# Block two's value tiles in one run ahead of the attention heads, instead of between them

## What was changed

PE runs the eight value halves right after the query and key tiles, ahead of the first scores; its loop over the heads holds only scores and transposes, and the transposes of step d follow in step d itself. ACT makes the high parts of c = 18 to 24 and the four values_out ahead of the lambda exponential, and move(d - 1) stands in step d. DVE makes the low parts up to c = 24 in one loop ahead of the lambda products. The operations are the same ones in another order.

```diff
@@ tensor @@
                 pe.wait_ge(lin_free, units + QK_T + LB)
+                for v in range(len(VALUE_TILES)):
+                    value_half(v, 0)
+                    value_half(v, 1)
                 for d in range(2):
                     scores(d)
                     sb_scores(d)
...
                     if d + 2 < 8:
                         scores(d + 2)
                         sb_scores(d + 2)
-                    value_half(d // 2, d % 2)
-                    if d >= 1:
-                        att_turn(d - 1)
-                att_turn(7)
+                    att_turn(d)
@@ scalar @@
+                for v in range(len(VALUE_TILES)):
+                    for c in range(2 * (QK_T + v) + 2, min(2 * (QK_T + v) + 4, 2 * IN2_T + 1)):
+                        high_part(rings, c, 0, pairs)
+                    values_out(v)
                 act.wait_ge(lam_in, l + 1)
...
                 for d in range(8):
-                    if d >= 2 and d % 2 == 0:
-                        values_out(d // 2 - 1)
                     soft(d)
                     sb_decay(d)
-                    if d >= 2:
-                        move(d - 2)
-                    if d + 1 < 8:
-                        high_part(rings, 2 * QK_T + d + 2, 0, pairs)
-                values_out(3)
-                move(6)
+                    if d >= 1:
+                        move(d - 1)
                 act.drain()
                 sb_log(0)
                 move(7)
@@ vector @@
-                for c in range(1, 2 * QK_T + 1):
+                for c in range(1, 2 * IN2_T + 1):
                     low_part(c, c // 2, number)
...
                     sb_scaled(d)
                     if d >= 1:
                         combined(d - 1)
-                    low_part(2 * QK_T + 1 + d, QK_T + (d + 1) // 2, number)
```

## What the kernel has to compute

```python
def token_mixer(h, w_in, lq1, lk1, lq2, lk2, subln_g, w_o, layer):
    proj = h @ w_in                                  # 1024 x 3072
    dq, dk, dv, sq, sk, sv = jnp.split(proj, [s1, s2, s3, s4, s5], axis=-1)
...
    for blk in range(S // Q_BLOCK):
        sc = jnp.einsum('bhmqd,bhmkd->bhmqk', dq[...], dk[...]) * scale
        sc = jnp.where(dist >= 0, sc - slopes * dist, -jnp.inf)
        p = jax.nn.softmax(sc, axis=-1)
        attn = p[:, :, 0] - lam * p[:, :, 1]
        diff_out.append(jnp.einsum('bhqk,bhkd->bhqd', attn, dv[...]))
        z = jnp.einsum('bgqd,bgkd->bgqk', sq[...], sk[...]) * scale
        log_fail = jnp.where(strict, jax.nn.log_sigmoid(-z), 0.0)
        log_later = lax.cumsum(log_fail, axis=3, reverse=True) - log_fail
        w = jnp.where(strict, jnp.exp(jax.nn.log_sigmoid(z) + log_later), 0.0)
        sb_out.append(jnp.einsum('bgqk,bgkd->bgqd', w, sv[...]))
...
    return mixed @ w_o
```

## The kernel as it stood

| | us |
|---|---|
| time, median of 3 runs | 3015.63 |
| lowest to highest | 3015.63 to 3016.75 |
| the profiled execution | 3019.1 |
| its span in the trace | 3017.5 |
| PE busy | 2890.4 (96%) |
| DVE busy | 1733.7 (57%) |
| ACT busy | 1260.0 (42%) |
| POOL busy | 34.5 (1%) |
| mean granted TensorE clock | 0.977 |

### Its profile

The page is one execution under the profiler, slowest core; times in us unless marked ns, Lnnn a source line. Parts: engine busy times, 40 slices in busy tenths (PEclk is TensorE's granted clock), DMA queues, the critical chain, the costliest instruction groups (busy, mean ns, idle before and its releaser), DMA issues.

```text
span 3017.5 us, 51003 instructions
## 1 busy us (share of the span) xinstructions
PE 2890.4 (96%) x17681; PEld 2350.9 (78%) x17681; DVE 1733.7 (57%) x3500; ACT 1260.0 (42%) x2152; POOL 34.5 (1%) x73
## 2 busy tenths in 40 slices
PE   7998999998998989999999999999899999999998
PEld 4784445784444979999998888888899999988886
DVE  3524222724223555996996555545479879955555
ACT  1032112022112554445775444445444467644444
POOL 0000000000000100000000000020000000000000
PEclk9998999998999989999999999999999999999999
DMA  9727998636997424554333555541444533345553
GB/s 385 295 84 324 413 400 353 257 111 260 411 396 318 151 84 154 182 180 167 135 132 140 191 184 187 189 156 72 152 166 173 192 140 127 129 179 190 185 185 134
DMA packets 85941, 623.25 MB, mean 207 GB/s; under 512 B 9680, under 2 KB 9680, under 8 KB 10128
## 3 DMA queue, kind: packets, MB, share of 16 engines
q1 hardware_dynamic: 84960, 617.66, 53.8%
q10 hardware_dynamic: 576, 2.65, 0.2%
q0 software_dynamic: 240, 0.82, 0.1%
HBM read 620.04 MB, written 1.05 MB: 206 GB/s over the span
## 4 chain that ended last, share of the span: by engine, by line
PE 88%; DVE 4%; DMA 3%; issue 2%; ACT 1%; SPq 1%; DVEq 1%; ACTq 0%
PE acc L649 25%; PE lin L649 21%; PE duo L649 9%; PE lin L835 7%; PE lin L611 6%; PE acc L1105 4%; PE duo L865 4%; PE duo L611 2%; DMA arena<-w_moe 2%; PE acc L883 2%; PE acc L685 1%; DVE w_lo L1563 1%; PE lin L752 1%; DMA arena<-w_ada 1%; PE duo L597 1%
## 5 line engine op out<-in xcount | busy, mean ns | idle before, releaser
L1156 ACT ACTIVATE w_hi<-slot 128x1024 fp32r<-128x1024 f32 x610 | 644.7, 1058 | 585.9 <-PE acc L649 394.5
L1563 DVE TENSOR_TENSOR w_lo<-slot,w_hi 128x1024 fp32r<-128x1024 f32 x609 | 744.1, 1223 | 184.6 <-ACT w_hi L1156 167.1
L649 PE MATMUL acc<-w_hi,x_parts 128*128 128x512 f32 x2176 | 554.4, 397 | 3.3 <-ACT w_hi L1156 3.3
L649 PEld LDWEIGHTS acc<-w_hi,x_parts 128*128 128x128 f32 x2176 | 409.4, 188 | 103.1 <-ACT w_hi L1156 3.7
L649 PE MATMUL lin<-x_parts,w_hi 128*128 128x256 f32 x3392 | 456.5, 286 | 10.4 <-ACT x_parts L1330 4.1
L649 PEld LDWEIGHTS lin<-x_parts,w_hi 128*128 128x128 f32 x3392 | 427.4, 191 | 14.5 <-ACT x_parts L1330 5.2
L649 PE MATMUL acc<-w_lo,x_parts 128*128 128x512 f32 x1088 | 299.0, 396 | 0.0
L1560 DVE TENSOR_TENSOR x_parts<-arena,x_parts 128x256 fp32r<-128x256 f32 x256 | 109.0, 426 | 320.8 <-ACT x_parts L1161 320.8
L649 PEld LDWEIGHTS acc<-w_lo,x_parts 128*128 128x128 f32 x1088 | 204.9, 188 | 50.0
L649 PE MATMUL lin<-x_parts,w_lo 128*128 128x256 f32 x1696 | 241.9, 285 | 1.0
L649 PE MATMUL duo<-x_parts,w_hi 128*128 128x256 f32 x1728 | 229.4, 285 | 4.2 <-ACT w_hi L1156 4.2
(11 more groups left out here) (356 smaller groups left out, 2943.5 us busy)
## 6 DMA issues: line engine op xcount, KB each, us to landing
slot<-wstream SPq DMA_DIRECT2D x349, 1024.0 KB, 4.8
arena<-w_moe SPq DMA_DIRECT2D x136, 1024.0 KB, 14.5
arena<-w_ada SPq DMA_DIRECT2D x28, 1024.0 KB, 8.8
slot<-w_moe SPq DMA_DIRECT2D x28, 1024.0 KB, 18.1
ada_home<-w_moe SPq DMA_DIRECT2D x28, 1024.0 KB, 14.8
ada_home<-w_ada SPq DMA_DIRECT2D x20, 1024.0 KB, 7.8
xT<-x_in ACTq DMA_DIRECT2D x1, 1024.0 KB, 4.9
out<-xT ACTq DMA_DIRECT2D x1, 1024.0 KB, 3.9
```

The source lines that it names most:

```text
L649: return mm(out_, a, b, start=start, stop=stop)
L1156: last = A(w_hi[c % 2][:, :], slot[j % SLOTS][:, (c % 2) * HALF:(c % 2 + 1) * HALF], ACT.Copy)
L1563: TT(w_lo[c % 2][:, :], slot[j % SLOTS][:, (c % 2) * HALF:(c % 2 + 1) * HALF], w_hi[c % 2][:, :].bitcast(F32), ALU.subtract).then_inc(slot ...
```

## Forecast, written ahead of the run

PE, busy 96% of the span, was taken as the bound, its value halves covering the softmax. Without that cover, 27.6 + 2.8 + 25.5 = 55.9 us, +11.6 and +13.0 by layer, gave 3040.2 us; 8-in-10 range 3032 to 3050.

## On the chip

The kernel now needs 0.89% more time.

The changed kernel takes 3043.09 us at the median against 3016.19 for the kernel before: a ratio of 1.0089, 95% interval 1.0072 to 1.0107, or 27 us more. A second comparison gave 1.0086 (1.0070 to 1.0103). The profiled execution took 3040.45 us, its span is 3038.8.

The account below looks back on a forecast made before the run.

Parts of the forecast that it names:

- Piece 1: Four value tiles run alone ahead of the heads, with three bare gaps for copies: 27.6 us a layer at full clock.
- the 1091 row: Trace row at 1091 to 1094 us: 1.6 us idle left the clock at 1.00, so value tiles were taken at full clock.
- Piece 2: Hand-over from value tiles to heads: last tile's copy, table load, Exp and lambda arithmetic before the first shifted, 2.8 us.
- Piece 3: Heads without value halves, from first shifted to L1010: DVE's cycles set the pace, 25.5 us a layer.
- A: Attention stage from PE's restart after query and key tiles to L1010: 55.9 us, against 44.3 and 42.9 before.
- Nothing behind L1010: After the first product of attention and values, same instructions in the same order, so no time added or saved.
- the spell: Half-clock stretch starting at L1010, 3.5 and 5.3 us; taken as unchanged, but might vanish (-1.7 and -2.6) or lengthen.
- The clock rival: In the heads the clock falls and PE becomes the bound, with a longer spell behind L1010: 3047.6 us, chance 0.14.
- the third step: Account of the heads with DVE as the bound, 25.5 us; PE dense there was named as the sign against it.
- PE the only pace: In the heads DVE cycles shrink without value work and PE binds: 3016.8 us; 0.05 within 0.2%, 0.02 faster.
- shorter cycles for wide heads: DVE cycles 5 to 7 near 2.55 us, heads 2.5 us shorter, clock spells behind L1010 gone: 3031 us, chance 0.07.

Follow-up runs that it names:

- two banks: Changed kernel with its four value tiles alternating between two PSUM banks instead of one; 3035.0 us, +17.9 against the kernel before.
- late kernel: Kernel before with value tiles 0 and 1 ahead of the heads, halves of tiles 2 and 3 in steps 4 to 7; +8.7 us (1.0029).
- early kernel: Kernel before with value tiles 0 and 1 ahead of the heads, halves of tiles 2 and 3 in steps 0 to 3; +22.1 us (1.0072).
- the run with fillers: The early kernel with 18 extra unread matmuls where PE waits for the lambda arithmetic; 3030.45 us, +12.9 against the kernel before.

## Afterwards

### Why the prediction was right, point by point

The forecast was 3040.2 us at the median, +24.6; measured +26.9 and, in the second comparison, +24.5, inside the range.

*Piece 1.* 27.6 forecast, 27.1 measured from PE's restart to the last closing. Each tile has 6.4 in the sum and took 6.33, each gap 0.68 and took 0.68. The clock stayed at 1.00 as argued from the 1091 row; two banks showed that the gaps belong to the copy.

*Piece 2.* 2.8 forecast, 2.80 measured. The table load was 1.28 us again, with the activation 0.01 behind it. The 2.66 us of the Trainium skill ("ScalarE: Activation LUTs", What ACT_TABLE_LOAD costs) would have been 1.4 a layer too long here.

*Piece 3.* 25.5 forecast, 25.49 measured. The DVE cycles read out of the kernel before held to 0.1 us. This is the term that decides, and it is shown from two sides: DVE work added to it appears in full (10.0 of 10.2 us), PE work added to it doesn't appear but for 0.3 us. In its last hop the account had the wrong one of two near equals: I had head 7's soft and decay as the last thing ahead of move(6) (22.5 us after the first shifted) and combined(6) with its transposes as earlier (22.2). Measured, ACT was done at 22.25 and the transposes, at half clock, at 22.48. That the sum still came to 25.5 has a little luck in it, about 0.2 us.

*A.* 55.9 us forecast from PE's restart, 55.4 and 55.5 measured in the first profile; +11.6 and +13.0 forecast, +11.2 and +12.7 measured.

*Nothing behind L1010.* In layer 0, 14.7 us to the residual before and 14.6 after. In layer 1, 15.9 before and 14.5 after: the spell was shorter, as I had allowed. The stretches beyond moved by 0.3 and -1.5 us.

*The clock rival* had 0.14, and its first half came true: the granted clock was 0.50 in the heads from 1057 on, and PE was busy without a break from 1060 to 1072. Its second half didn't: DVE never waited for PE, and no longer spell followed. How near it was the half-clock stretch of the late kernel shows. I had tied the clock and the price together; the arithmetic that separates them (2.6 to 3.2 us on PE at half clock, hardly under DVE's cycle) stood in the text. The test that I named, "if PE is dense there, the third step was wrong", was a bad test for that reason: PE was dense and the step was right. DVE's gaps were the sign to read. The Trainium skill, "TensorE: Matmul & The Clock Gate", HAM oscillation, says that repeated idle gaps bring the low clock. The trace agrees at the start of the heads, where PE idled 2.29 us and the granted clock then went to 0.50; that it stayed there through 12 us in which PE hardly idled is not explained by gaps.

*The other two rivals* (PE the only pace, 3016.8 us; shorter cycles for wide heads, 3031) fell with the 3.20 us cycles.

Where I worked out new kernels by the same account, I was 1.6 us a layer too low in A for the late case and up to 2.0 for the early one. In the early one the run with fillers puts it down to PE at half clock. In the late one the chain points the same way (scores and transposes at 2.84 us a step, the first half at 3.80), but no run with the clock restored tests it. That step of the account, PE at full clock, was the forecast's too; there it did no harm, as DVE never had to wait for PE.

### What to carry to other kernels

Independent matmuls between the steps of a softmax are cover; to price their removal, count the time of one step on each engine without them and take the longest, which here was VectorE at 2.5 to 3.2 us against 1.3 to 1.6 of PE at full clock. Count PE at half clock too: at 2.6 to 3.2 it was close behind. When a filler is to be moved, move it to where PE waits: one half of eight put into the wait ahead of the first maximum gained 8 us, and all eight put ahead lost 27. An engine that is busy all the time at half clock need not be the bound; see who waits for whom.

### What the runs showed of the hardware that I had not expected

A wait on PE cost more than its length. Filling the wait for the first maximum (1.5 us) or splitting the one ahead of L1010 (2.05 us) shortened B by 3.4 to 4.0 us a layer, because in the kernel before both are followed by a spell at half clock in wide matmuls, 3.5 to 6.8 us at 0.50 to 0.52 in the three of the earlier trace rows. There a value half took 4.75 us and, in the early kernel, 5.49, against 2.81 to 3.17 at full clock. Matmuls that nobody reads paid for themselves: 116 more a layer made the changed kernel 4.9 us faster at the median, 2.6 of it in B, and 18 a layer made the early one shorter by 2.9 and 1.6 us in A. And the granted clock stayed at 0.50 for 12 us in which the profile has PE busy 11.9, with score matmuls on 64 rows and transposes, as it had in 216.8 to 226.6 of the kernel before. Behind L1010 in the changed kernel it was back at 1.00 after 3.5 us of wide ones; in layer 1 of the kernel before it took 5.3.
